# A hybrid decoder step: output weights loaded in place, the norm weight spread by TensorE, the gate exponents moved

## The chip, the core and the metric

The kernel runs on one core of a Trainium2 chip. The metric is the device time of one execution in microseconds (us). Engines are named as the profile names them: PE is TensorE (PEld its weight loads), DVE is VectorE, ACT is ScalarE, POOL is GpSimd, and SP is SyncE, which here only issues DMAs; SPq is its queue.

## The reference

One layer for a prompt of 1024 tokens and 8 samples of 8 tokens (64 more rows). `x` is normalised, projected by `w_in` to 24 blocks of 128 columns and a narrow block of gates, goes through two groups of heads side by side, and then through `w_out` and a SwiGLU feed-forward block.

```
hn   = rmsnorm(x, norm1);  proj = hn @ w_in
xr, yr, qkv, z, (b, a) = split(proj)
# group 1, RG-LRU (512 channels)
xc   = causal_conv(xr);  gr, gi = sigmoid(blocks(xc) @ wa), sigmoid(blocks(xc) @ wi)
h    = linear scan over time of (a = exp(-8 gr softplus(-lam)), u = sqrt(1-a^2) gi xc)
rg   = gelu(yr) * h
# group 2, gated delta rule (4 heads of 128), chunks of 64 tokens
q,k,v = silu(causal_conv(qkv)), q and k normalised
beta = sigmoid(b);  g = -exp(A_log) * softplus(a + dt_bias)
per chunk: (I + tril(beta k k' decay)) [u w] = beta [v, k exp(gc)]
   v_new = u - w S;  o = q S + (q k' decay) v_new;  S = S exp(g_last) + k_tail' v_new
y = x + [rg, norm(o) * silu(z)] @ w_out;  y = y + down(silu(gate(hn2)) * up(hn2)); final rmsnorm
```
The prompt starts with S = 0. The samples have states of their own, from DRAM.

## The kernel before

**Products.** Matrices are split in a high and a low part, and every product with a weight is made of three matmuls: high by high (L87), low by high (L88), high by low (L89). So each weight block of 128 columns (8 x 128 x 128 values, 512 KB) is loaded as `w_raw`, copied to `w_hi` by ACT (L744, `split_next`), and subtracted to `w_lo` by DVE (L917, `split_w`), while PE works at the block before. Two buffers take turns. Tokens go in nine tiles of 128 (the ninth is the 64 sample rows), which PE turns (L511, `transposes`), and matmuls run over three groups of 364, 364 and 360 tokens. A block is 72 matmuls.

**Start.** `first_consts` loads a table of exponents, the norm weight (already spread over 128 partitions, 512 KB) and the identity; x and the first weights go through the same SP queue. Per tile ACT squares, POOL takes the root (`norm_tile`), DVE multiplies (`xn`, L902), PE turns, ACT and DVE evacuate (`ht_hi`, `ht_lo`). PE turns four tiles, then mixes `early` products of the first blocks with the transposes of later tiles. POOL makes the first two low parts (`low_first`) between the roots.

**Order of the blocks.** Tiles 0 to 7 are the RG group (two for each 128 channels j), `TQ` = 8 to 19 are q, k and v, `TZ` = 20 to 23 are z. While j is projected, ACT does the gates of j - 1 (`rg_tile`: Tanh, Exp, Sqrt over rows of 1112), DVE convolves (`rg_convolve`) and scans, POOL copies the history into `rb_x` and counts `rg_hist`. In `rg_tile(1)` ACT runs `gate_exponents`, the exponentials of the gated delta rule's decays, after which POOL's `gate_decays` can go on; its order is `rg_tile(0)`, `rg_tile(1)`, `gate_decays`, `rg_tile(2)`, `rg_tile(3)`. From QKV tile 2 on PE also makes the decays, key products (`kp`) and triangular systems of the chunks between the groups of a tile.

**SP's queue** is written out by hand: stores of finished tiles, scratch tables, and weight loads (`load_w`), two tiles ahead. On this queue transfers land in the order of issue.

**z and output weights.** ACT's `z(j)` waits for two output-weight tiles (`wo_raw`, two buffers), copies them to `wo_hi` (L877), then evacuates z (L885, L886). DVE makes `wo_lo`. SP loads a pair as the pair before has been used.

**Sample stage and chunks.** `mixer_block` first treats the samples (PE L1605: their states by their keys, 64 small matmuls), whose inputs come by DMA through SP after the last z store, then loops over the eight pairs of chunks: `solve` (L1506), `key_state` (L1493), `query_state` (L1516), new state. The output projection of each chunk runs between. After that the feed-forward block is PE work to the end.

Of the kernel before, what the change touches and what calls it, by code (L numbers as in the profile page):

```python
# [15 lines left out]
ALU = mybir.AluOpType  # L16
# [83 lines left out]
def build(nc, i, o, scratch):  # L100
# [30 lines left out]
    wo_hi = B("wo_hi", [P, KT, D], F32R)  # L131
    wo_lo = B("wo_lo", [P, KT, D], F32R)
# [70 lines left out]
def input_block(nc, i, o, scratch, psum, B, k):  # L203

    cst, cs, ident, ht_hi, ht_lo, normw = (k[n] for n in ("cst", "cs", "ident", "ht_hi", "ht_lo", "normw"))
    wo_hi, wo_lo, samp_qkv, samp_z, samp_rg = (k[n] for n in ("wo_hi", "wo_lo", "samp_qkv", "samp_z", "samp_rg"))
    beta, g, edec, esamp, minus_half, eps_col, gnw = (
# [31 lines left out]
    squares_of_x = B("squares_of_x", [P, D])  # L239
    before_rb = B.at  # L240
# [13 lines left out]
    wo_raw = [B(f"wo_raw{s}", [P, D]) for s in range(2)]  # L254
# [23 lines left out]
    ssq, root, xn_done = S("in_ssq"), S("in_root"), S("xn_done")  # L278
    xt_done, ht_hi_done, xt_free = S("xt_done"), S("ht_hi_done"), S("xt_free")
# [21 lines left out]
    first_consts = ((k["expo"][:, :], i["expo"]), (normw[:, :], i["norm1"]), (ident, i["cst"][:, 0]))  # L301
# [18 lines left out]
    def wo_tile(j, s, n):  # L320

        return (4 * j + 2 * s + n + KT // 2) % KT
# [25 lines left out]
    def sync(eng):  # L348
# [61 lines left out]

        for t in range(QKV):
# [12 lines left out]
            if 5 <= t <= 8:  # L424
                c = 2 * (t - 5)
                store_pre(c)
                store_pre(c + 1)
                if t <= 6:
                    eng.wait_ge(gram, c + 2)
                    load_k(c + 4)  # L430
                    load_k(c + 5)
            if t == 8:
                for q in range(2):
                    eng.wait_ge(pre_out[q], 96 * NC // 2)
                eng.dma_start(acomp[:, :, :], scratch["a"].rearrange("c h b j i -> (c h b) j i")).then_inc(a_in, 16)
            if t == 9:
# [12 lines left out]
        def load_wo(j, s):  # L449
            for n in range(2):  # L450
                eng.wait_ge(wo_hi_done, 4 * j + 2 * s)
                eng.wait_ge(wo_lo_done, 4 * j + 2 * s)
                eng.dma_start(wo_raw[n][:, :], i["w_out"][wo_tile(j, s, n)]).then_inc(wo_in[n], 16)

# [3 lines left out]

        for s in range(2):
            load_wo(0, s)  # L460
            load_w(TZ + s, s)
        store_z(0, 0)
        eng.wait_ge(sol, SOL)
# [6 lines left out]
        store_z(0, 1)  # L470
        load_wo(1, 0)
# [5 lines left out]
        eng.wait_ge(d_out, 32)  # L477
        eng.wait_ge(cb_conv, 4 * QKV)
        for name, table in (("d", d_all), ("dt", d_turned)):
            eng.dma_start(table[:, :, :, :].rearrange("p c h i -> p (c h) i"),  # L480
                          scratch[name].rearrange("c h b j i -> (b j) (c h) i")).then_inc(d_ld, 16)
        load_wo(1, 1)
        eng.wait_ge(w_hi_done, TZ + H)
        eng.wait_ge(w_lo_done, TZ + H)
        for h in range(2):
            eng.dma_start(states[h], i["state_S"][h]).then_inc(ss_pre, 16)
        store_z(1, 0)
        eng.wait_ge(ss_pre, 32)
        eng.wait_ge(proj, 3 * (TZ + 3))
        for h in (2, 3):  # L490
            eng.dma_start(states[h], i["state_S"][h]).then_inc(ss_pre, 16)
# [4 lines left out]
        eng.dma_start(ue_all[:, :, 0:P], scratch["ue"][0].rearrange("p (w n) -> p w n", n=P)).then_inc(kq_ld, 16)  # L496
        store_z(1, 1)

    def tensor(eng):
# [43 lines left out]
        def early(first, last):  # L543

            for u in range(first, last):
                (t, n), f = EARLY[u // KT], u % KT
                if f == 0:
                    eng.wait_ge(w_hi_done, t + 1)
# [28 lines left out]
        for m in range(4):  # L577
            transposes(m)
        for m in range(4, MT):
            early(3 * (m - 4), 3 * (m - 3))  # L580
            transposes(m)
        early(3 * (MT - 4), 5 * KT)
# [1829 lines left out]
```

## Time and profile before

| | |
|---|---|
| median of 3 runs | 1407.17 us (1404.64 to 1408.01) |
| profiled execution | 1404.84 us, span of the trace 1403.1 us |
| mean granted clock of PE | 0.981 of full speed |
| PE busy | 1359.4 us (97%), 7764 matmuls |
| PEld busy | 1256.6 us (90%) |
| DVE, ACT, POOL busy | 632.9, 382.3, 153.1 us (45%, 27%, 11%) |
| DMA | 116.52 MB, mean 83 GB/s |
| HBM | 88.04 MB read, 27.78 MB written |

The execution's own time is 1.74 us above its span. In the page's 40 slices (35 us each) PE shows 9 tenths or more everywhere but in the first slice (6), in the tenth (7), where the sample stage falls, in the eleventh (8) and in the last (7); the granted clock is below 9 tenths in slices eleven (7) and twelve (6) alone.

### The profile page before, as it was taken

The numbers are of one execution on the slowest core, as the hardware profiler recorded it, in microseconds if no ns is written. First come the engines' busy times: TensorE is split into PE (matmuls) and PEld (weight loads), VectorE is DVE, ScalarE is ACT, GpSimd is POOL, SyncE is SP. The second block draws the span as 40 slices with busy tenths as digits, with TensorE's granted clock in tenths as the row PEclk, the third lists the DMA queues.
The fourth block names the chain that finished last, engine by engine and source line by source line (L and its number), as shares of the span: only waits on it lengthen the run. The fifth ranks groups of instructions, "written<-read, shape, count | busy, mean of one in ns | idle before, by whom it ended". The sixth has DMA issues, their size and how long they took to land.

```text
span 1403.1 us, 19430 instructions
## 1 busy us (share of the span) xinstructions
PE 1359.4 (97%) x7764; PEld 1256.6 (90%) x7764; DVE 632.9 (45%) x923; ACT 382.3 (27%) x766; POOL 153.1 (11%) x225
## 2 busy tenths in 40 slices
PE   6999999999789999999999999999999999999997
PEld 5889999999658888889999999998989898989896
DVE  6446646468345556543423333333342424242427
ACT  6457653323232223222121202020202020202013
POOL 4032034330021322200000000000000000000001
PEclk9999999999769999999999999999999999999999
DMA  6111122644854433344010101010101010100003
GB/s 207 55 50 49 60 75 96 197 130 157 235 163 128 136 113 119 107 178 160 30 61 30 60 30 60 30 60 30 60 30 60 30 60 30 60 30 30 0 0 127
DMA packets 77330, 116.52 MB, mean 83 GB/s; under 512 B 18912, under 2 KB 52640, under 8 KB 77280
## 3 DMA queue, kind: packets, MB, share of 16 engines
q1 hardware_dynamic: 77280, 115.84, 24.7%
q8 instruction: 32, 0.52, 0.2%
q14 instruction: 18, 0.15, 0.0%
HBM read 88.04 MB, written 27.78 MB: 83 GB/s over the span
## 4 chain that ended last, share of the span: by engine, by line
PE 54%; DVE 1%; issue 0%; ACT 0%; POOLq 0%; POOL 0%; ACTq 0%
PE bank L88 18%; PE bank L89 18%; PE bank L87 18%; PE bank L2198 1%; DVE acc L2306 1%; PE bank L2199 0%; PE bank L2196 0%; DVE gu_first_raw L2264 0%; DVE gu_raw L2264 0%; ACT gu_raw L2248 0%; DVE acc L2312 0%; DVE dn_raw L2310 0%; POOLq L2122 0%; POOL fstat L2325 0%; ACTq L2122 0%
## 5 line engine op out<-in xcount | busy, mean ns | idle before, releaser
L87 PE MATMUL bank<-ht_hi,w_hi 128*128 128x364 f32 (+1 forms) x576 | 195.7, 340 | 0.6 <-issue 0.6
L2276 DVE TENSOR_TENSOR hf<-sg,bank 128x364 f32<-128x364 f32 (+1 forms) x66 | 35.1, 532 | 344.0 <-PE bank L89 344.0
L88 PE MATMUL bank<-ht_lo,w_hi 128*128 128x364 f32 (+1 forms) x576 | 189.2, 328 | 0.0
L89 PE MATMUL bank<-ht_hi,w_lo 128*128 128x364 f32 (+1 forms) x576 | 188.9, 328 | 0.0
L87 PE MATMUL bank<-ht_hi,gu_first_hi 128*128 128x364 f32 (+1 forms) x528 | 174.1, 330 | 2.0 <-PEq L173 2.0
L89 PE MATMUL bank<-ht_hi,gu_first_lo 128*128 128x364 f32 (+1 forms) x528 | 174.1, 330 | 0.0
L88 PE MATMUL bank<-ht_lo,gu_first_hi 128*128 128x364 f32 (+1 forms) x528 | 174.1, 330 | 0.0
L88 PE MATMUL bank<-ht_lo,gu_hi 128*128 128x364 f32 (+1 forms) x528 | 172.9, 327 | 0.0
L89 PE MATMUL bank<-ht_hi,gu_lo 128*128 128x364 f32 (+1 forms) x528 | 172.6, 327 | 0.0
L87 PE MATMUL bank<-ht_hi,gu_hi 128*128 128x364 f32 (+1 forms) x528 | 172.3, 326 | 0.0
L2306 DVE TENSOR_TENSOR acc<-acc,bank 128x512 f32<-128x512 f32 x198 | 132.6, 685 | 85.6 <-PE bank L89 85.6
L89 PE MATMUL bank<-dn_hi,h_lo 128*128 128x512 f32 x352 | 137.2, 390 | 0.0
L88 PE MATMUL bank<-dn_lo,h_hi 128*128 128x512 f32 x352 | 137.1, 390 | 0.0
L87 PE MATMUL bank<-dn_hi,h_hi 128*128 128x512 f32 x352 | 136.9, 389 | 0.0
L2226 ACT ACTIVATE sg<-bank 128x364 f32<-128x364 f32 (+1 forms) x66 | 31.2, 473 | 354.6 <-PE bank L89 353.4
L87 PEld LDWEIGHTS bank<-ht_hi,w_hi 128*128 128x128 f32 x576 | 108.6, 188 | 4.1 <-issue 2.2
L88 PEld LDWEIGHTS bank<-ht_lo,w_hi 128*128 128x128 f32 x576 | 108.5, 188 | 2.4 <-issue 1.0
L89 PEld LDWEIGHTS bank<-ht_hi,w_lo 128*128 128x128 f32 x576 | 108.5, 188 | 0.0
L2228 ACT ACTIVATE h_hi<-hf 128x364 fp32r<-128x364 f32 (+1 forms) x66 | 33.5, 508 | 271.4 <-DVE hf L2276 271.4
L87 PEld LDWEIGHTS bank<-ht_hi,gu_first_hi 128*128 128x128 f32 x528 | 99.8, 189 | 2.6 <-issue 2.2
L88 PEld LDWEIGHTS bank<-ht_lo,gu_first_hi 128*128 128x128 f32 x528 | 99.7, 189 | 0.4
L89 PEld LDWEIGHTS bank<-ht_hi,gu_first_lo 128*128 128x128 f32 x528 | 99.8, 189 | 0.0
(287 smaller groups left out, 2154.7 us busy)
## 6 DMA issues: line engine op xcount, KB each, us to landing
w_raw<-in_w_in SPq DMA_DIRECT2D x24, 512.0 KB, 4.4
dn_raw<-in_w_down SPq DMA_DIRECT2D x22, 512.0 KB, 4.3
scratch_qkv<-cb_y SPq DMA_DIRECT2D x12, 512.0 KB, 2.7
gu_first_raw<-in_w_gate SPq DMA_DIRECT2D x11, 512.0 KB, 3.6
gu_first_raw<-in_w_up SPq DMA_DIRECT2D x11, 512.0 KB, 4.4
gu_raw<-in_w_gate SPq DMA_DIRECT2D x11, 512.0 KB, 3.6
gu_raw<-in_w_up SPq DMA_DIRECT2D x11, 512.0 KB, 4.4
xin<-in_x SPq DMA_DIRECT2D x8, 512.0 KB, 5.1
```

The costliest lines, as they stand in the source:

```text
L87: pe.matmul(out, w_hi, x_hi, start=start, stop=False)
L88: pe.matmul(out, w_hi, x_lo, start=False, stop=False)
L89: return pe.matmul(out, w_lo, x_hi, start=False, stop=stop)
L2198: eng.matmul(out[0:TS, :], h_hi[:, s, SEQ:T], dn_lo[:, s, cols], start=False, stop=False)
L2226: eng.activation(sg[b][:, 0:m], psum[2 * b][:, 0:m], ACT.Silu).then_inc(sg_done, 1)
L2228: eng.activation(h_hi[:, s, a:a + m], hf[b][:, 0:m], ACT.Copy).then_inc(h_hi_done, 1)
L2276: eng.tensor_tensor(hf[b][:, 0:m], sg[b][:, 0:m], psum[2 * b + 1][:, 0:m], ALU.mult).then_inc(hf_done, 1)
L2306: eng.tensor_tensor(part, part, psum[4 + 2 * (p % 2) + half][:, :], ALU.add).then_inc(acc_done, 1)
```

## The change

- **Start.** `norm1` arrives as one row of 4 KB. POOL sets a row of ones, PE spreads the weight with two matmuls of 512 columns into two banks (it waits for the constants first), and DVE copies it from there to `normw` before its first tile. `early` starts after three transposed tiles instead of four. `low_first` is cut into halves, one behind each of the roots 2 to 5.
- **RG stage.** `gate_exponents` is cut in two: beta and the arguments (`gate_arguments`) go behind the Tanh of `rb_t`, the exponentials behind the Exp of `rb_r`. ACT's `gate_rows_below` is spread differently over j = 2 and 3.
- **Loads.** `load_k` goes ahead of the two `store_pre` of its step. `wo_raw` is one buffer for all eight output-weight tiles, at the address of `wo_lo`, which is computed in place. The first four tiles are loaded at the end of QKV step t = 8, ahead of the `load_w` of step 9 (which brings the weights of QKV tile 11), the other four ahead of the last two `load_w`.
- **z.** ACT's `z` converts only the first four `wo_hi`, in `z(0)`, ahead of the evacuations; the last four are converted in the sample stage (`wo_high`), and DVE's `wo_low` stands there too. Sample states, tables and z stores change places in SP's order.
- **Chunks.** For t = 1, where the state is zero, `key_state` and `query_state` are left out; DVE copies `vp` to the right-hand side and sets that part of the output to zero.

```diff
@@ -129,6 +129,7 @@
...
+    wo_raw = Plan(nc, B.at)("wo_raw", [P, KT, D])
...
@@ -237,6 +239,8 @@
...
+    norm_row = B("norm_row", [1, D])
+    one_row = B("one_row", [1, P])
...
@@ -298,7 +302,7 @@
...
-    first_consts = ((k["expo"][:, :], i["expo"]), (normw[:, :], i["norm1"]), (ident, i["cst"][:, 0]))
+    first_consts = ((k["expo"][:, :], i["expo"]), (norm_row[:, :], i["norm1"]), (ident, i["cst"][:, 0]))
...
@@ -317,9 +321,9 @@
...
-    def wo_tile(j, s, n):
...
-        return (4 * j + 2 * s + n + KT // 2) % KT
+    def wo_tile(u, n):
...
+        return (2 * u + n + KT // 2) % KT
...
@@ -407,6 +411,11 @@
...
+        def load_wo(u):
+            for n in range(2):
+                f = wo_tile(u, n)
+                eng.dma_start(wo_raw[:, f, :], i["w_out"][f]).then_inc(wo_in[u // 2], 16)
...
@@ -423,16 +432,18 @@
...
-                store_pre(c)
-                store_pre(c + 1)
...
+                store_pre(c)
+                store_pre(c + 1)
...
+                for u in range(2):
+                    load_wo(u)
...
@@ -446,20 +457,20 @@
...
-        def load_wo(j, s):
-            for n in range(2):
-                eng.wait_ge(wo_hi_done, 4 * j + 2 * s)
-                eng.wait_ge(wo_lo_done, 4 * j + 2 * s)
-                eng.dma_start(wo_raw[n][:, :], i["w_out"][wo_tile(j, s, n)]).then_inc(wo_in[n], 16)
...
+        for u in (2, 3):
+            load_wo(u)
...
-            load_wo(0, s)
...
+        store_z(0, 1)
+        eng.wait_ge(w_hi_done, TZ + H)
+        eng.wait_ge(w_lo_done, TZ + H)
+        for h in range(2):
+            eng.dma_start(states[h], i["state_S"][h]).then_inc(ss_pre, 16)
...
@@ -467,33 +478,25 @@
...
-        store_z(0, 1)
-        load_wo(1, 0)
+        eng.wait_ge(d_out, 32)
+        eng.wait_ge(cb_conv, 4 * QKV)
+        for name, table in (("d", d_all), ("dt", d_turned)):
+            eng.dma_start(table[:, :, :, :].rearrange("p c h i -> p (c h) i"),
+                          scratch[name].rearrange("c h b j i -> (b j) (c h) i")).then_inc(d_ld, 16)
...
-        eng.wait_ge(d_out, 32)
-        eng.wait_ge(cb_conv, 4 * QKV)
-        for name, table in (("d", d_all), ("dt", d_turned)):
-            eng.dma_start(table[:, :, :, :].rearrange("p c h i -> p (c h) i"),
-                          scratch[name].rearrange("c h b j i -> (b j) (c h) i")).then_inc(d_ld, 16)
-        load_wo(1, 1)
-        eng.wait_ge(w_hi_done, TZ + H)
-        eng.wait_ge(w_lo_done, TZ + H)
-        for h in range(2):
-            eng.dma_start(states[h], i["state_S"][h]).then_inc(ss_pre, 16)
-        store_z(1, 0)
-        eng.wait_ge(ss_pre, 32)
-        eng.wait_ge(proj, 3 * (TZ + 3))
-        for h in (2, 3):
-            eng.dma_start(states[h], i["state_S"][h]).then_inc(ss_pre, 16)
...
+        eng.wait_ge(ss_pre, 32)
+        for h in (2, 3):
+            eng.dma_start(states[h], i["state_S"][h]).then_inc(ss_pre, 16)
+        store_z(1, 0)
...
@@ -545,6 +548,7 @@
...
+                    eng.wait_ge(norm_set, 3)
...
@@ -574,12 +578,17 @@
...
-        for m in range(4):
+        eng.wait_ge(norm_set, 1)
+        for half in range(2):
+            mm = eng.matmul(psum[half][:, :], one_row[:, :], norm_row[:, half * BANK:(half + 1) * BANK],
+                            start=True, stop=True)
+        mm.then_inc(norm_mm, 1)
+        for m in range(3):
...
-        for m in range(4, MT):
-            early(3 * (m - 4), 3 * (m - 3))
+        for m in range(3, MT):
+            early(3 * (m - 3), 3 * (m - 2))
...
-        early(3 * (MT - 4), 5 * KT)
+        early(3 * (MT - 3), 5 * KT)
...
@@ -730,13 +739,16 @@
...
+            eng.wait_ge(exp_done, 2)
+            eng.activation(e, e, ACT.Exp, scale=-1.0)
+            eng.activation(alog[:, 0:H], alog[:, 0:H], ACT.Exp).then_inc(exp_done, 1)
...
+        def gate_arguments():
...
+            x, e, relu = (sp[:, m, 0:MT * H] for m in (0, 1, 5))
...
-            eng.wait_ge(exp_done, 2)
-            eng.activation(e, e, ACT.Exp, scale=-1.0)
-            eng.activation(alog[:, 0:H], alog[:, 0:H], ACT.Exp).then_inc(exp_done, 1)
-            eng.activation(beta[:, :, :], graw[:, :, 0:H], ACT.Sigmoid)
...
@@ -767,8 +779,8 @@
...
-            if j >= 2:
-                gate_rows_below(*((0, 12), (20, 32))[j - 2])
+            if j == 3:
+                gate_rows_below(16, 28)
...
@@ -777,12 +789,10 @@
...
-                if j >= 2 and n == 1:
-                    gate_rows_below(*((12, 20), (32, MT * H))[j - 2])
+                if j == 3 and n == 1:
+                    gate_rows_below(28, MT * H)
...
-            if isinstance(j, int) and j == 1:
-                gate_exponents()
...
@@ -795,9 +805,16 @@
...
+            if j == 1:
+                eng.activation(beta[:, :, :], graw[:, :, 0:H], ACT.Sigmoid)
+                gate_arguments()
...
+            if j == 1:
+                gate_exponents()
...
+            if j == 2:
+                gate_rows_below(0, 16)
...
@@ -864,19 +881,13 @@
...
-        def z(j, prefetch):
+        def z(j):
...
-                for n in range(2):
-                    eng.wait_ge(wo_in[n], 16 * (2 * j + s + 1))
-                    if j == 0:
-                        for q in range(2):
-                            eng.wait_ge(pre_out[q], 96 * NC // 2)
-                    if j == 1:
-                        eng.wait_ge(d_out, 32)
-                        eng.wait_ge(d8_out, 16)
-                    eng.activation(wo_hi[:, wo_tile(j, s, n), :], wo_raw[n][:, :],
-                                   ACT.Copy).then_inc(wo_hi_done, 1)
...
+                    for n in range(2):
+                        eng.wait_ge(wo_in[0], 64)
+                        f = wo_tile(s, n)
+                        eng.activation(wo_hi[:, f, :], wo_raw[:, f, :], ACT.Copy).then_inc(wo_hi_done, 1)
...
@@ -885,11 +896,11 @@
...
-                if prefetch:
-                    split_next(TZ + 2 * j + s, s, TZ // 2 + j + 2)
...
-        z(0, True)
-        z(1, False)
+                if j == 0:
+                    split_next(TZ + s, s, TZ // 2 + 2)
...
+        z(0)
+        z(1)
...
@@ -1080,26 +1095,22 @@
...
-        def z(j):
-            for s in range(2):
-                for n in range(2):
-                    eng.wait_ge(wo_hi_done, 4 * j + 2 * s + n + 1)
-                    eng.tensor_tensor(wo_lo[:, wo_tile(j, s, n), :], wo_raw[n][:, :],
-                                      f32(wo_hi[:, wo_tile(j, s, n), :]),
-                                      ALU.subtract).then_inc(wo_lo_done, 1)
-                if j == 0:
-                    split_w(TZ + s + 2, s)
-                    for c in range(*((20, 26), (26, BL - 1))[s]):
-                        eliminate(xt, acomp, xtmp, BL, c, sol)
...
-        z(0)
+        for s in range(2):
+            for n in range(2):
+                f = wo_tile(s, n)
+                eng.wait_ge(wo_hi_done, 2 * s + n + 1)
+                eng.tensor_tensor(wo_lo[:, f, :], wo_raw[:, f, :], f32(wo_hi[:, f, :]),
+                                  ALU.subtract).then_inc(wo_lo_done, 1)
+            split_w(TZ + s + 2, s)
+            for c in range(*((20, 26), (26, BL - 1))[s]):
+                eliminate(xt, acomp, xtmp, BL, c, sol)
...
-        z(1)
...
+        eng.memset(one_row[:, :], 1.0).then_inc(norm_set, 1)
...
@@ -1111,15 +1122,17 @@
...
-        def low_first(t):
+        def low_first(t, half):
+            at = slice(half * KT // 2, (half + 1) * KT // 2)
...
-            eng.tensor_tensor(w_lo[t][:, :, :], w_raw[t][:, :, :], f32(w_hi[t][:, :, :]),
-                              ALU.subtract).then_inc(w_lo_done, 1)
+            ins = eng.tensor_tensor(w_lo[t][:, at, :], w_raw[t][:, at, :], f32(w_hi[t][:, at, :]), ALU.subtract)
+            if half:
+                ins.then_inc(w_lo_done, 1)
...
-            if m in (2, 4):
-                low_first(m // 2 - 1)
+            if 2 <= m <= 5:
+                low_first(m // 2 - 1, m % 2)
...
@@ -1336,6 +1351,10 @@
...
+    def old_after(t):
...
+        return max(t, 1)
...
@@ -1383,7 +1402,6 @@
...
-        eng.wait_ge(wo_lo_done, KT)
...
@@ -1510,8 +1528,6 @@
...
-            if t == 1:
-                eng.wait_ge(m_["o_done"], 1)
...
@@ -1519,6 +1535,8 @@
...
+            if t == 1:
+                eng.wait_ge(m_["sq_q"], 1)
...
@@ -1562,6 +1580,7 @@
...
+                        eng.wait_ge(wo_lo_done, KT)
...
@@ -1626,7 +1645,8 @@
...
-            key_state(t)
+            if t >= 2:
+                key_state(t)
...
@@ -1636,7 +1656,8 @@
...
-            query_state(t)
+            if t >= 2:
+                query_state(t)
...
@@ -1743,10 +1764,20 @@
...
+        def wo_high(u):
+            eng.wait_ge(wo_in[1], 64)
+            for n in range(2):
+                f = wo_tile(u, n)
+                eng.activation(wo_hi[:, f, :], wo_raw[:, f, :], ACT.Copy).then_inc(wo_hi_done, 1)
...
+        eng.wait_ge(d_out, 32)
+        eng.wait_ge(d8_out, 16)
+        wo_high(2)
...
+        wo_high(3)
...
@@ -1817,9 +1847,12 @@
...
-            eng.wait_ge(m_["tmp_mm"], t + 1)
...
+            if t == 1:
+                eng.tensor_copy(rhs[:, :, :], vp[:, :, :]).then_inc(m_["rhs_done"], 1)
+                return
+            eng.wait_ge(m_["tmp_mm"], old_after(t))
...
@@ -1829,9 +1862,11 @@
...
-            eng.wait_ge(m_["o1_mm"], t + 1)
...
+                eng.memset(o_[1][:, :, :], 0.0).then_inc(m_["o_done"], 1)
+                return
+            eng.wait_ge(m_["o1_mm"], old_after(t))
...
@@ -1929,9 +1964,18 @@
...
+        def wo_low(u):
+            for n in range(2):
+                f = wo_tile(u, n)
+                eng.wait_ge(wo_hi_done, 2 * u + n + 1)
+                eng.tensor_tensor(wo_lo[:, f, :], wo_raw[:, f, :], f32(wo_hi[:, f, :]),
+                                  ALU.subtract).then_inc(wo_lo_done, 1)
...
+        wo_low(2)
+        wo_low(3)
...
@@ -2345,7 +2389,8 @@
...
-    for n, s in (("norm1", f("norm1")[0]), ("norm2", f("norm2")[0]), ("norm3", f("final_norm"))):
+    i["norm1"] = f("norm1")
+    for n, s in (("norm2", f("norm2")[0]), ("norm3", f("final_norm"))):
...
```

## Rows read from the trace of the kernel before

**Rows 1.** The waits of PE: who waited <- for whom: us in all, times, longest one.
```profile
PE bank L1430 <- ACT samp_z L886: 9.6, 1, 9.6
PE bank L635 <- DMA kp<-scratch_qkv: 2.8, 2, 1.9
PE bank L574 <- ACT rb_r L791: 2.7, 1, 2.7
```
**Rows 2.** Timeline of the start, engines POOL, DVE and PE: start, us, engine, line.
```profile
6.98 0.19 POOL L1110 TENSOR_TENSOR in_stat<-in_stat,expo 128x1 f32<-128x1 f32 x1 [6.54 <-DMA cst<-in_cst]
...
7.90 1.28 DVE L902 SCALAR_TENSOR_TENSOR xn<-xin,in_stat,normw 128x1024 f32<-128x1024 f32 x1 [7.90 <-POOL in_stat L1112]
...
12.91 1.29 DVE L910 TENSOR_TENSOR ht_lo<-bank,ht_hi 128x512 fp32r<-128x512 f32 x2 [0.85 <-ACT ht_hi L696]
...
19.77 1.97 PE L511 MATMUL bank<-cst,xn 128*128 128x128 f32 x8 [2.35 <-DVE xn L902]
21.39 0.65 PE L87 MATMUL bank<-ht_hi,w_hi 128*128 128x364 f32 x1
```
**Rows 3.** Timeline, two later instructions of PE and DVE, for their durations.
```profile
410.92 3.75 PE L1534 MATMUL bank<-kq_all,kt 64*128 64x512 f32 x4 [0.50 <-DVE s_state L1868]
...
431.45 0.69 DVE L1837 TENSOR_TENSOR o<-bank,edec 128x512 f32<-128x512 f32 x1 [1.58 <-PE bank L1516]
```
**Rows 4.** Timeline around the RG tiles, engines ACT, POOL, DVE and PE.
```profile
91.73 0.19 ACT L738 ACTIVATE alog<-alog 128x4 f32<-128x4 f32 x1
...
102.44 1.32 ACT L799 ACTIVATE rb_r<-rb_r,rg_now 128x1112 f32<-128x1112 f32 x1
...
109.71 2.36 POOL L1167 COPY rb_x<-hist_rg 128x24 f32<-128x24 f32 x1
...
112.27 0.17 DVE L982 COPY rg_now<-rg_calc 128x4 f32<-128x4 f32 x1 [0.20 <-DVE rb_h L1003]
...
117.36 1.22 DVE L917 TENSOR_TENSOR w_lo<-w_raw,w_hi 128x1024 fp32r<-128x1024 f32 x1
...
119.90 1.41 PE L574 MATMUL bank<-rb_xc,rg_w 128*128 128x372 f32 x4
```
**Rows 5.** Timeline around QKV tile 11, engines SP's queue, ACT and PE.
```profile
299.24 0.38 SPq L374 DMA_DIRECT2D w_raw<-in_w_in  x1
...
303.61 1.06 ACT L744 ACTIVATE w_hi<-w_raw 128x1024 fp32r<-128x1024 f32 x1 [9.02 <-DMA w_raw<-in_w_in]
...
306.61 0.33 PE L87 MATMUL bank<-ht_hi,w_hi 128*128 128x364 f32 x1
```
**Rows 6.** Timeline of ACT at the last z tile.
```profile
374.36 1.06 ACT L877 ACTIVATE wo_hi<-wo_raw 128x1024 fp32r<-128x1024 f32 x1 [6.70 <-DMA wo_raw<-in_w_out]
375.65 1.06 ACT L877 ACTIVATE wo_hi<-wo_raw 128x1024 fp32r<-128x1024 f32 x1 [0.23 <-DMA wo_raw<-in_w_out]
...
377.62 0.23 ACT L886 ACTIVATE samp_z<-bank 128x64 f32<-128x64 f32 x1
```
**Rows 7.** Timeline of the sample stage, engines SP's queue, POOL and PE.
```profile
381.06 2.67 SPq L457 DMA_DIRECT2D scratch_z<-cb_y  x1
...
389.22 1.26 POOL L2001 TENSOR_TENSOR d<-cst,d_turned 128x512 f32<-128x512 f32 x1 [33.14 <-DMA scratch_z<-cb_y]
...
398.58 1.08 PE L1506 MATMUL bank<-rhs,ts 64*64 64x128 f32 x8
...
420.43 2.07 PE L1493 MATMUL bank<-state,kq_all 128*128 128x128 f32 x8
```
**Rows 8.** Windows of 1 us: PE, PEld, DVE, ACT, POOL busy (count), granted clock, DMA share, GB/s.
```profile
371.00:372.00 1.00, 0.00 (x0) 0.00 (x0) 0.00 (x0) 0.00 (x0) 0.00 (x0) 0.50 1.52 188
...
398.00:399.00 1.00, 1.00 (x8) 0.83 (x9) 0.32 (x1) 0.00 (x0) 0.00 (x0) 1.00 1.16 289
...
424.00:425.00 1.00, 1.00 (x6) 1.00 (x5) 0.85 (x3) 0.42 (x1) 0.00 (x0) 0.53 0.10 29
```

More of the change, by code:

```diff
@@ L206, in input_block @@
     wo_hi, wo_lo, samp_qkv, samp_z, samp_rg = (k[n] for n in ("wo_hi", "wo_lo", "samp_qkv", "samp_z", "samp_rg"))
+    wo_raw = k["wo_raw"]
     beta, g, edec, esamp, minus_half, eps_col, gnw = (
@@ L253, in input_block @@
     cb_y = [B(f"cb_y{s}", [P, W]) for s in range(2)]
-    wo_raw = [B(f"wo_raw{s}", [P, D]) for s in range(2)]
     us = B("us", [TS, H, TS])
@@ L278, in input_block @@
     ssq, root, xn_done = S("in_ssq"), S("in_root"), S("xn_done")
+    norm_mm, norm_set = S("norm_mm"), S("norm_set")
     xt_done, ht_hi_done, xt_free = S("xt_done"), S("ht_hi_done"), S("xt_free")
@@ L918, in split_w @@
                               ALU.subtract).then_inc(w_lo_done, 1)
+        eng.wait_ge(norm_mm, 1)
+        for half in range(2):
+            eng.tensor_copy(normw[:, half * BANK:(half + 1) * BANK], psum[half][:, :]).then_inc(norm_set, 1)
+        eng.wait_ge(norm_set, 3)
         norm_tile(0)
@@ L1252, in mixer_block @@
     wo_hi, wo_lo, samp_qkv, samp_z, samp_rg = (k[n] for n in ("wo_hi", "wo_lo", "samp_qkv", "samp_z", "samp_rg"))
+    wo_raw = k["wo_raw"]
     edec, esamp, expo, gnw, ft, sv, ne = (k[n] for n in ("edec", "esamp", "expo", "gnw", "ft", "sv", "ne"))
@@ L1258, in mixer_block @@
     d_all, d_turned, kq_all, ue_all = (before[n] for n in ("d_all", "d_turned", "kq_all", "ue_all"))
-    d_ld, ss_pre, kq_ld, ts_in, st_out, z_out, evac_done, proj, wo_lo_done = (
-        before[n] for n in ("d_ld", "ss_pre", "kq_ld", "ts_in", "st_out", "z_out", "evac_done", "proj", "wo_lo_done"))
+    d_ld, ss_pre, kq_ld, ts_in, st_out, z_out, evac_done, proj, d_out, d8_out = (
+        before[n] for n in ("d_ld", "ss_pre", "kq_ld", "ts_in", "st_out", "z_out", "evac_done", "proj", "d_out", "d8_out"))
+    wo_in, wo_hi_done, wo_lo_done, wo_tile = (before[n] for n in ("wo_in", "wo_hi_done", "wo_lo_done", "wo_tile"))
     TILES = 2 * R + QKV + H
@@ L1788, in vector @@
         eng.wait_ge(z_out[0], 16 * H // 2)
-        eng.wait_ge(wo_lo_done, KT)
         eng.tensor_scalar(gscale[:, :], gnw[:, :], P ** -0.5, None, ALU.mult)
@@ L1848, in update_state @@
             eng.wait_ge(m_["ds_mm"], ds_after(t))
-            eng.wait_ge(m_["o1_mm"], t + 1)
+            eng.wait_ge(m_["o1_mm"], old_after(t))
             for h in range(H):
```

## The prediction, made before the changed kernel ran

> **What bounds the kernel now.** I read four views in this order: the page's shares, the waits of PE, the timeline around each wait, and windows of 1 us for the granted clock. The shares say that PE is busy for 97% of the span and the next engine, DVE, for 45%: only what makes PE wait, what adds or removes PE work, and what lowers PE's clock can move the end. Three of PE's waits touch the change: 9.6 us at the last z tile for ACT, 2.8 us in two waits for `kp` loads, 2.7 us for ACT's Tanh [rows 1]. The edits can win at most these 15.1 us, what the sample stage gains by starting earlier, and the matmuls left out. The windows show what a wait costs besides: it lowers the clock. At 371 us, in the 9.6 us wait, the granted clock is 0.50 of full, the lower of the two levels (1.2 and 2.4 GHz), and at the end of the sample stage, where PE works from 420.43 on, it is still 0.53 at 424 [rows 7, 8].
>
> **Start.** The norm weight's 512 KB leave the queue ahead of the identity. Two loads of 512 KB that ACT waited for one after the other came 375.65 - 374.36 = 1.29 us apart [rows 6], so the constants are there at 6.98 - 1.3 = 5.7 instead of 6.98 [rows 2]. The nearest row for fp32 matmuls of 512 columns is 3.75 us, for two of the code that the trace counts as four [rows 3]; at that price the two new ones end at 9.5. DVE's copy of 128 x 512 out of a bank takes 0.69 [rows 3]; two of them end at 10.9, and the first `xn` begins then and not at 7.90 [rows 2]: 3.0 later. But one tile less stands before the first product. The first `ht_lo` came 5.0 behind the first `xn` [rows 2], so at 15.9; it, two `xn` and two more `ht_lo` of 1.29 take until 22.4 and PE would begin there. If ACT, no longer busy with other things when the first transposes end, lets the first `ht_lo` go 1.5 earlier, it is 20.9. Middle 21.7, against 21.39. Then the transposes of tile 3, 1.97 us at low clock [rows 2], which filled idle time, stand in the way of products, at about 1.3 between the low and the full clock. Together **+1.6**, bounds 20.9 - 21.39 + 1.0 = +0.5 and 22.4 - 21.39 + 2.0 = +3.0.
>
> **Exponentials moved.** ACT's exponentials stood ahead of the Tanh of `rb_r`, for which PE waited. With them behind it that wait goes: **-2.7** [rows 1]. What is late next: POOL's `gate_decays` waits for the last of them, which ended at 91.92 [rows 4]. It now comes behind the Exp of `rb_r`, which ended at 103.76 and moves up by the 2.7: 101.1, and with beta, the arguments and two exponentials (0.19 the last [rows 4]) at most 0.8 more, so 101.9. POOL's work is 10 us late. Behind `gate_decays` in POOL's order is `rg_tile(2)`, whose first instruction, the history copy, began at 109.71 with no idle before it and took until 112.07 [rows 4]: 20.1 us from the end of the exponentials. Part of that was slow while DVE worked (the copy took 2.36 during a scan). I take 16.7 us instead: the copy ends at 118.6. Queued behind it is DVE's `rg_convolve(2)`, which began at 112.27, and behind that on DVE the `w_lo` of tile 6, which ended at 118.58, 6.3 after [rows 4]. Now 118.6 + 6.3 = 124.9. PE took up tile 6 at 119.90 [rows 4], would now do so at 117.2, and waits for that `w_lo`: **+7.7**. If POOL keeps its 20.1 it is +11.1; if the work after the exponentials took only 13 us it would be +4.0. A wait of that length also costs clock: the 9.6 us wait had the clock at 0.50, and in the row of 420.43 and the window of 424 PE works for at least 4 us before full clock is granted [rows 7, 8]. Half of 4 us is lost: **+2.0**, bounds 0 and twice that.
>
> **kp loads ahead of the stores.** They are late now because two `store_pre` are ahead of them on the queue. Moved past them, the 2.8 of [rows 1] go: **-2.8**. The stores are late by the loads, but their readers come tiles later; with that cover gone at most the same 2.8 would come back.
>
> **Output weights in step 8.** Four loads of 512 KB go ahead of the load that was issued at 299.24. ACT waited 9.02 us for that one, converted it at 303.61, and PE began the tile at 306.61 [rows 5]. Between 303.61 and 306.61 lie ACT's 1.06 and DVE's 1.22 [rows 4, 5], so the slack is 0.7. Four times 1.29 is 5.2, less 0.7 is 4.5. At the 289 GB/s of the window at 398 [rows 8] four take 7.3, less 0.7 is 6.6. I take **+5.0**, with bounds 0 (if PE's tile before is itself late by the other stalls, or the queue does not hold it back) and 6.6, and the clock after it **+1.8**.
>
> **z and sample stage.** ACT waited 6.70 and 0.23 us for output weights ahead of the last evacuation and spent 2 x 1.06 on them [rows 6]: 9.05. Without them `samp_z`, which ended at 377.85, ends at 368.8, and the 9.6 us wait of PE [rows 1] goes. But four output-weight loads, not two, now stand ahead of the last two `load_w`, which makes a z tile late by up to 2 x 1.29; I take 1.6. The last z store then leaves at 370.4 and not at 381.06. It landed 8.2 later, when POOL, which waited for it, went on at 389.22, and `solve` followed 9.4 behind at 398.58 [rows 7]. The queue holds as many transfers as before, now pressed into less time, so I give the landing 11 us instead of 8.2: 381.4, and `solve` at 391.0: **-7.6**, bounds -10 (as fast a landing as before) and 0 (see the rivals). The conversions of the last four output weights, 4 x 1.06 on ACT and 4 x 1.22 on DVE, go into that stage, where both engines wait for transfers; without that cover they cost at most their 4.9. A colder start of the sample chain: **+1.8**, bounds 0 and 4.7, the latter the half of 9.4.
>
> The windows show the clock at 1.00 from 398 on, right behind transposes and 16-column matmuls [rows 8]. The Trainium skill ("TensorE: Matmul & The Clock Gate", section "Part 4: PE-mode transpose") says that transposes don't count as busy for the clock. By the row the clock is back while the stage is made of little else; by the rule it would stay low through the stage, a rival below.
>
> **Zero state.** Eight `key_state` matmuls took 2.07 at low clock at 420.43 [rows 7]; eight `query_state` matmuls of the same size at full clock take about 1.0, as `solve` 1.08 [rows 7]. Both go: **-2.9**, bounds -2 and -3.1. The copies that DVE does instead (0.69 [rows 3]) stand where it evacuated.
>
> **Sum.** 1.6 - 2.7 + 7.7 + 2.0 - 2.8 + 5.0 + 1.8 - 7.6 + 1.8 - 2.9 = +3.9. The profiled execution took 1404.84 us, so 1408.7; its own kernel's median lies 2.3 above it at 1407.17. Against that median the forecast is **1411.1 us**, slower by a little under 0.3%, which is about what a measurement of this kernel can tell from no change (4.2 us: 1403.0 to 1411.4).
>
> **Rivals.**
> 1. *The exponentials' new place costs nothing* (the other side). If POOL is through with the copy before about 111 us, the convolution's work stays hidden. That is 9 us for `gate_decays` instead of the 17 or 20 of [rows 4]; or DVE's part must come free. For it speaks that DVE's scan ends earlier by 2.7; against it that the copy began without a gap. Without the 7.7 and the 2.0: 1401.4, faster. Point of decision: the copy's end at 118.6 must be before 110.9.
> 2. *The output weights of step 8 hold nothing back*, because PE reaches tile 11 late through the other waits or transfers overlap. Against it: ACT waited for that load already, and slack is 0.7 [rows 5]. Without 6.8: 1404.3, same.
> 3. *The sample stage gains nothing*, because the transfers that it needs (states, tables, the z stores, `v_in`) end no earlier: the queue's bytes are the same and 188 to 289 GB/s move in that stretch [rows 8]. Then `solve` stays at 398.58: +7.6, 1418.7, slower.
> 4. *It gains more*: a landing as fast as before and no loss of clock, -2.4 - 1.8: 1406.9, same.
> 5. *Clock by the rule on transposes*: if the stage from `solve` at 391.0 stays low, matmuls of [rows 7] such as `solve` (1.08 at full clock) and its followers lose about 3 more: 1414, slower. The rule is the Trainium skill's, named above.
>
> **Chances.** The forecast 0.37, rival 1 0.16, 2 0.13, 3 0.12, 4 0.12, 5 0.10. The forecast's own bounds (start -1.1 to +1.4, POOL -3.7 to +3.4, loads -0.5 to +1.6) give 1406 to 1416, and lie on both sides of the 0.3% line, more above than below. Slower: 0.22 of the forecast, 0.12, 0.10: 0.44. Same: 0.15 of the forecast, 0.10 of rival 2, 0.04 of rival 4: 0.29. Faster: rival 1 with 0.16, the rest of 2 and 4, 0.11: 0.27. The range that leaves out 2 in 10 reaches from below rival 1, 1398, to 1420 above rival 3; its ends are where two rivals come together.
>
> **What would show it.** In the changed kernel's profile: PE's waits hold a new one of 4 to 11 us before tile 6 (released by DVE's `w_lo`, with POOL's history copy ending near 118), a new one of 4 to 7 us near 305 released through ACT by `w_raw`, none for `kp`, and none of 9.6 for `samp_z`; the last z store leaves before 372, and `solve` starts between 389 and 393 plus what came before it. I am wrong if the first new wait is absent, if PE arrives at tile 11 with its weights there, or if `solve` moves by less than 4 us.

## The result, and the profile after

The changed kernel takes 1415.35 us (median of 4 runs, 1413.23 to 1415.87), the kernel before 1405.91 beside it (4 runs); the ratio is 1.0063 with a 95% interval of 1.0038 to 1.0088. It is slower by some 9 us. The profiled execution took 1413.23 us (span 1411.5), 8.4 more than that of before. The forecast was slower by 3.9: the direction is right and the time lies in the range, but the loss is about twice the forecast one. (In the page of the kernel before, the slices in which PE is low are the eleventh and the twelfth, the same two in which the clock is low, and not the tenth and the eleventh.)

The waits of PE in the changed kernel, in the columns of [rows 1]:

```profile
PE bank L578 <- DVE w_lo L928: 9.1, 1, 9.1
PE bank L87 <- issue: 8.0, 2, 6.6
PE bank L1624 <- DMA s_state<-in_state_S: 5.7, 1, 5.7
...
PE bank L87 <- DVE ht_lo L921: 3.5, 1, 3.5
...
PE bank L644 <- DVE up L1049: 1.9, 2, 1.3
PE bank L659 <- DVE up L1049: 0.6, 1, 0.6
```

The three waits of [rows 1] are gone. In their place stand both forecast ones (9.1 before RG tile 6; 6.6 before QKV tile 11, which the view puts down to no engine), 2.5 us for DVE's `up`, for which the forecast had only an upper bound (2.8) and no term, and inside the sample stage one for sample states, which was not forecast.

The start, as in [rows 2]. The spreading takes 3.78, DVE's copies 1.29; the first `xn` begins at 10.50 (forecast 10.9) and the first product at 21.91 (forecast 21.7):

```profile
5.28 3.78 PE L583 MATMUL bank<-norm_row,one_row 1*128 1x512 f32 x4 [5.28 <-DMA cst<-in_cst]
...
9.17 1.29 DVE L933 COPY normw<-bank 128x512 f32<-128x512 f32 x2 [9.17 <-PE bank L583]
10.50 2.48 DVE L913 SCALAR_TENSOR_TENSOR xn<-xin,in_stat,normw 128x1024 f32<-128x1024 f32 x2
...
21.91 0.64 PE L87 MATMUL bank<-ht_hi,w_hi 128*128 128x364 f32 x1 [3.53 <-DVE ht_lo L921]
```

The RG tiles, as in [rows 4], in the order ACT, POOL, DVE, PE. Reading down, each row is released by the one above: the last exponential ends at 105.01, POOL's power operation alone takes 6.15, its history copy comes at 121.14, DVE's convolution directly after it, `w_lo` ends at 127.84, PE goes on at 128.37. A table load of 1.28 us that was not in the forecast stands ahead of beta, between the Tanh and the Exp of `rb_r`; in the kernel before, beta's load stood at 91.93, in front of the Tanh:

```profile
100.39 1.28 ACT L809 ACT_TABLE_LOAD   x1
101.68 0.23 ACT L809 ACTIVATE beta<-graw 128x36 f32<-128x36 f32 x1
...
104.82 0.19 ACT L744 ACTIVATE alog<-alog 128x4 f32<-128x4 f32 x1
...
105.59 6.15 POOL L1156 TENSOR_TENSOR sp<-sp,expo 128x36 f32<-128x36 f32 x1
...
121.14 0.20 POOL L1180 COPY rb_x<-hist_rg 128x24 f32<-128x24 f32 x1
...
121.54 0.17 DVE L997 COPY rg_now<-rg_calc 128x4 f32<-128x4 f32 x1 [8.25 <-POOL rb_x L1180]
...
126.62 1.22 DVE L928 TENSOR_TENSOR w_lo<-w_raw,w_hi 128x1024 fp32r<-128x1024 f32 x1
...
128.37 2.22 PE L578 MATMUL bank<-rb_xc,rg_w 128*128 128x372 f32 x3 [9.07 <-DVE w_lo L928]
```

The clock over that wait, in the columns of [rows 8]: half from within the wait until about 133.3 us, 4.9 us of work at half clock, so 2.4 lost.

```profile
124.00:127.00 3.00, 0.00 (x0) 0.00 (x0) 2.96 (x3) 0.00 (x0) 0.23 (x1) 0.50 0.00 0
...
132.00:133.00 1.00, 1.00 (x5) 1.00 (x4) 0.00 (x0) 0.00 (x0) 0.00 (x0) 0.50 0.00 0
133.00:134.00 1.00, 1.00 (x6) 0.88 (x5) 0.00 (x0) 0.00 (x0) 0.00 (x0) 0.83 0.00 0
```

QKV tile 11, as in [rows 5]: the four output-weight loads stand 2.0 us of issue ahead of the weight load, and ACT waits 16.36 us for it instead of 9.02:

```profile
312.12 1.90 SPq L418 DMA_DIRECT2D wo_raw<-in_w_out  x4
314.12 0.52 SPq L378 DMA_DIRECT2D w_raw<-in_w_in  x1
...
322.04 1.06 ACT L756 ACTIVATE w_hi<-w_raw 128x1024 fp32r<-128x1024 f32 x1 [16.36 <-DMA w_raw<-in_w_in]
...
324.46 0.64 PE L87 MATMUL bank<-ht_hi,w_hi 128*128 128x364 f32 x1 [6.60 <-issue]
```

The sample stage, as in [rows 7]. PE enters it at 387.29 (before: 367.14) and reaches `solve` at 410.57, after 23.3 us instead of 31.4. Of these, waits of PE are 6.2 us instead of 10.3, and its work takes 17.1 instead of 21.2:

```profile
390.00 1.82 SPq L498 DMA_DIRECT2D s_state<-in_state_S  x2
391.87 0.91 SPq L462 DMA_DIRECT2D scratch_z<-cb_y  x2
...
387.29 1.47 PE L1448 MATMUL bank<-cst,samp_qkv 128*64 128x128 f32 x12
...
398.88 7.01 PE L1624 MATMUL bank<-samp_qkv,s_state 128*128 128x16 f32 x32 [5.68 <-DMA s_state<-in_state_S]
...
410.57 1.08 PE L1524 MATMUL bank<-rhs,ts 64*64 64x128 f32 x8 [0.22 <-DVE rhs L1857]
```

The same stretch of PE in the kernel before. Between the 9.6 us wait and `solve` PE is idle for 0.71 us only:

```profile
377.91 1.06 PE L1430 MATMUL bank<-cst,samp_qkv 128*64 128x128 f32 x4 [9.56 <-ACT samp_z L886]
...
379.95 13.84 PE L1605 MATMUL bank<-samp_qkv,s_state 128*128 128x16 f32 x64
...
397.99 0.66 PE L1430 MATMUL bank<-cst,v_in 128*128 128x128 f32 x4 [0.71 <-DMA v_in<-scratch_qkv]
```

How late the same work is in the two profiled executions: first product +0.5 (21.91 against 21.39), tile 6 +8.5 (128.37 against 119.90), QKV tile 11 +17.9 (324.46 against 306.61), `solve` +12.0 (410.57 against 398.58), end of the span +8.4.

### The profile page after: what moved, and what is told of

Same layout as the page of the kernel before. It is cut to its first block, busy times and chain, and to the rows that moved or that the text cites. A ratio compares the mean times of both kernels' runs of the same rounds, so it can differ in the third digit from the quotient of the medians.

```text
span 1411.5 us, 19396 instructions
## 1 busy us (share of the span) xinstructions
PE 1359.5 (96%) x7752; PEld 1253.9 (89%) x7752; DVE 633.0 (45%) x922; ACT 380.1 (27%) x765; POOL 153.0 (11%) x228
## 4 chain that ended last, share of the span: by engine, by line
PE 54%; DVE 1%; issue 0%; ACT 0%; POOLq 0%; POOL 0%; ACTq 0%
PE bank L88 18%; PE bank L87 18%; PE bank L89 18%; PE bank L2242 1%; DVE acc L2350 1%; PE bank L2243 0%; PE bank L2240 0%; DVE gu_first_raw L2308 0%; DVE gu_raw L2308 0%; ACT gu_raw L2292 0%; DVE acc L2356 0%; DVE dn_raw L2354 0%; POOLq L2166 0%; POOL fstat L2369 0%; ACTq L2166 0%
```

## The experiments

Each kernel was run 12 times (the last two 6 times) and is compared with the kernel before, run beside it on the same chip; the median of that was 1404.51 us for the first four kernels, 1405.82 for the next four, 1404.73 for the last three. The intervals in brackets are 95% intervals. 0.1% is 1.4 us.

**History copy first.** Only the order on POOL:

```
         rg_tile(1)
+        rg_tile(2)'s history copy
         gate_decays()
         eng.memset(ts[:, :, :], 0.0).then_inc(ts_zero, 1)
-        rg_tile(2)
+        rg_tile(2)'s state copies
```

> The changed kernel with one thing moved: POOL copies the history of RG tile 2 ahead of the decays instead of behind them. Theory A (the 9.1 us wait of PE before tile 6 comes from POOL's order alone): the wait is gone and the clock does not fall after it (about 3 us), so 12 us less than the changed kernel: near 1403 us, ratio to the kernel before 0.998. Rival (another input of the convolution, or ACT's later square root, is as late): a wait of 5 us or more stays before tile 6, time near 1410 to 1415.

Measured: 1404.8 us, ratio 0.9999 (0.9982 to 1.0016). In its waits only 1.1 us is left of the 9.1, now for ACT, while tile 11's is still there:

```profile
PE bank L87 <- issue: 7.0, 2, 5.5
...
PE bank L578 <- ACT rb_gy L794: 1.1, 1, 1.1
```

So, with the exponentials in their new place, it is POOL's order that makes the wait; one moved copy of 0.2 us takes back as much as the whole change loses. Against the changed kernel's ratio that is 0.64%, 9 us, where the wait and its clock come to 11.5; 1.1 of it is left.

**Exponentials back in front of the Tanh**, in the changed kernel (the code in short):

```
+            if j == 1:
+                gate_arguments(); gate_exponents(); beta
             split_next(2 * j + 1, 1, j + 2)
...
-            if j == 1: beta, gate_arguments()   # behind rb_t
-            if j == 1: gate_exponents()         # behind rb_r
```

> The changed kernel with ACT's exponentials back in front of the Tanh of RG tile 1. Theory A: the 9.1 us wait before tile 6 and its clock go, the 2.7 us wait before the gates of tile 4 returns: 9 to 10 us less than the changed kernel, near 1406 us, ratio to the kernel before 1.000. Rival (the wait before tile 6 is due to something else of the change): still above 1410 us.

Measured: 1408.78 us, ratio 1.0017 (0.9998 to 1.0035). The wait before tile 6 is gone and the old one is back, 2.7 us:

```profile
PE bank L578 <- ACT rb_r L805: 2.7, 1, 2.7
```

The rival falls. By time the gain is 6.5 us against the 9 to 10 expected, within what the two intervals allow.

**Output weights behind step 9's load**, on top of the history copy first:

```
             if t >= 2:
                 load_w(TQ + t, s)
+            if t == 9:
+                for u in range(2):
+                    load_wo(u)
...
-                for u in range(2):      # was at the end of t == 8
-                    load_wo(u)
```

> The kernel with the history copy first, and the first four loads of output weights put behind the weight load of QKV step 9 instead of ahead of it. Theory B (those four loads, 5 to 6 us of the queue, are what makes tile 11 wait 6.6 us): that wait goes with 1.4 us of clock, 8 us less than the kernel with the history copy first: near 1395 us, ratio 0.992. Rival (the queue is full anyway and the wait only moves to the next weight load or to the z tiles): less than 2 us gained.

Measured: 1400.93 us, ratio 0.9965 (0.9946 to 0.9983); against the history copy first (1404.8) 3.9 us less and not 8. Of the wait of 5.5 at tile 11 1.5 is left, but 0.9 appears at the first z tile, and the one at the third z tile grows from 1.5 to 2.8 (its load is behind the other four output weights, untouched here):

```profile
PE bank L87 <- issue: 5.2, 3, 2.8
```

Theory and rival each have a part: the loads did hold tile 11 back, and half of the gain was given back by the next loads on the same queue.

**Zero state left out**, alone in the kernel before (`key_state` and `query_state` only for t >= 2, DVE's copy and memset for t = 1).

> The kernel before with one part of the change alone: the products with the zero state left out for the first prompt chunk. Prediction's step: 2.9 us less, 1403 us, ratio 0.998, with 16 matmuls fewer. Rival (they stood where PE otherwise waits for DVE or for the clock): under 1 us.

Measured: 1400.53 us, ratio 0.9967 (0.995 to 0.9984): 4.6 us less, interval 2.2 to 7.0; the trace has 16 matmuls fewer and is 2.2 us shorter. The step holds. In this trace the waits for `kp`, which this edit doesn't touch, are 1.7 us and not 2.8: that term, too, was one execution's figure.

**kp loads ahead**, alone in the kernel before:

```
+                if t <= 6:
+                    eng.wait_ge(gram, c + 2)
+                    load_k(c + 4)
+                    load_k(c + 5)
                 store_pre(c)
                 store_pre(c + 1)
-                (the same lines)
```

> The kernel before with one part of the change alone: the kp loads ahead of the two store_pre of their step. Prediction's step: both waits for kp go, 2.8 us less, ratio 0.998. Theory C, from the changed kernel's waits (2.5 us for DVE's up, which waits until the stores have emptied its buffer): the kp waits go and waits for up of 2 to 2.5 us take their place, so within 1 us of the kernel before, ratio 1.000.

Measured: 1410.24 us, ratio 1.0028 (1.001 to 1.0046): slower by 4 us (1.4 to 6.5), which neither expected. In its waits the kp waits are gone and `up` takes their place:

```profile
PE bank L635 <- DVE up L1034: 2.2, 2, 1.5
...
PE bank L87 <- issue: 1.8, 3, 1.0
...
PE bank L650 <- DVE up L1034: 0.6, 1, 0.6
```

DVE's `up` needs its buffer stored by the `store_pre` of the pair before. The waits of `up` that end with that store, in the kernel before and here (all its waits together: 29.0 and 32.2):

```profile
DVE up L1034 <- DMA scratch_a<-up: 4.1, 3, 1.5
...
DVE up L1034 <- DMA scratch_a<-up: 19.6, 5, 7.8
```

The stores are the ones that the loads now stand in front of, and what follows them on the queue is late too: 1.0 us of the 1.8 is at QKV tile 11. By the trace (span 1405.6 against 1403.1) the edit gives back all of its 2.8 and 2.5 us more.

**The new start alone**, in the kernel before (row of the norm weight, two matmuls, two copies, three tiles, halves).

> The kernel before with the new start alone: norm weight as one row spread by PE, three tiles before the first products, low parts in halves. Prediction's step: 1.6 us more. Theory D, from the changed kernel's trace (first product 0.5 later, tile 3's last evacuation 2.2 later): 2 us more, ratio 1.0015, first product near 22 us. Rival (the smaller load frees the queue and the start gains): 1 us less or better.

Measured: 1410.34 us, ratio 1.0033 (1.0016 to 1.005): 4.6 us more, interval 2.2 to 7.0. The first product is at 21.88 and the gates of tile 4 at 97.60 instead of 94.92: 2.7 late. The profiled execution is 5.6 us longer, and most of what lies beyond the 2.7 is clock. It fell at 83 to 87 us, with PE busy all the time, about 1 us behind 18 matmuls of 8 columns (80.3 to 82.5), and again after the 2.7 us wait, which before left it at 1.00. Neither fall is the new start's own. The first stands in 7 of the 13 traces, and two of these have the start of the kernel before; of the six traces with the 2.7 us wait, three have the second. The last row is of the zero state left out, whose program is that of the kernel before up to the chunks. The rows have PE's busy time (count), clock, DMA share, GB/s:

```profile
80.00:85.00 5.00, 5.00 (x32) 0.82 0.00 0
85.00:90.00 5.00, 5.00 (x28) 0.84 0.25 105
95.00:100.00 5.00, 2.40 (x5) 0.68 0.02 3
100.00:105.00 5.00, 5.00 (x17) 0.63 0.01 2
...
80.00:85.00 5.00, 5.00 (x22) 0.66 0.15 61
```

What the start costs is better read from all traces: the first gate products of tile 4, ahead of that wait, begin at 89.31 to 89.74 in the four with the start of before and at 91.52 to 92.94 in the eight with the new one.

**Three tiles and halves, norm weight as before:**

> The kernel before with three tiles before the first products and the low parts in halves, but the norm weight loaded as before, 512 KB. If the spreading by PE and DVE is what costs at the start (theory D), this one starts its products at 21 us or before and is within 1 us of the kernel before, on either side; if the order of tiles and halves costs, it is 2 us more, like the new start as a whole.

Measured: 1406.64 us, ratio 1.0013 (0.9996 to 1.0031). First product at 21.39, exactly where it was, and not at 21 or before; gates of tile 4 at 96.54, 1.6 late. So the order of tiles already costs 1.6 in this trace. The 1.1 more of the trace above holds a fall of the clock that this one doesn't have; the first gate products of tile 4 are at 90.93 here, so by the range above the spreading adds 0.6 to 2.0. By time the two are not told apart from this alone (the intervals overlap).

**Sample states early**, on top of the output weights behind step 9's load:

```
+        eng.wait_ge(ss_pre, 32)
+        eng.wait_ge(proj, 3 * (TZ + 3))
+        for h in (2, 3):
+            eng.dma_start(states[h], i["state_S"][h]).then_inc(ss_pre, 16)
         eng.wait_ge(sol8, SOL8)
...
-        (the two loads, behind the kq and ue loads)
```

> The kernel with history copy first and output weights behind step 9's load, and SP loads the third and fourth sample state as soon as the z tile before the last is through, ahead of the small loads. Theory E (the wait of 5 us for these states in the sample stage is what keeps the stage from gaining more): that wait goes, solve comes 3 to 5 us earlier, ratio to the kernel before near 0.993. Rival (the last z stores and the conversions of output weights in that stage are as late): wait gone, solve within 1.5 us of where it was, no gain.

Measured: 1399.69 us, ratio 0.9953 (0.9936 to 0.997), 0.12% less than without, inside the intervals. The wait for the states is gone, and `solve` at 395.24 is 3.6 earlier, but next late is ACT:

```profile
392.54 1.92 PE L1638 MATMUL bank<-cst,on 128*64 128x128 f32 x8 [3.61 <-ACT on L1788]
...
395.24 1.97 PE L1530 MATMUL bank<-rhs,ts 64*64 64x128 f32 x8
```

Theory E holds for the place of `solve`; in the time most of it is within the noise. The trace tells why: without the early states the clock is back at 1.00 from 398.5 on; with them the stage, now earlier, runs at half until about 400.7, and five microseconds behind `solve` only 1.1 of the 3.6 are left.

**Conversions at the end of the z tiles**, on top of that (`wo_high(2)`, `wo_high(3)` behind `z(1)` on ACT, `wo_low` likewise on DVE):

> The kernel with the states early, and the last four output-weight conversions put back on ACT and DVE at the end of the z tiles, ahead of the sample stage. Theory F (with the states early the stage waits 3.6 us for ACT, whose conversions stand in front of the evacuation, and DVE's stand in front of the keys): that wait goes, solve comes 2 to 4 us earlier, ratio near 0.993. Rival (the last z store's landing sets the stage now): wait moves to the store, under 1 us.

Measured: 1400.17 us, ratio 0.9966 (0.9947 to 0.9985). ACT's wait is gone, `solve` comes at 393.35, 18.0 us behind PE's entry instead of 20.7, and next late is the load of `v_in`, behind the z stores (1.4 us). The profiled span fell by 2.9 (1398.1 to 1395.2), the median did not. Inconclusive by time.

**kp behind the stores, second four output weights behind the weight loads**, on top of that:

> As the kernel with the conversions early, with the kp loads behind the stores again (2.5 us of waits for up go, up to 2.8 us of waits for kp return, and the stores are on time) and the second four output-weight loads behind the last two weight loads (the z tile's 2.3 us wait goes). Sum 2 to 4 us less than it: ratio near 0.990. Rival (the loads moved behind land too late for their conversions, or kp waits return in full): no gain.

Measured: 1392.04 us, ratio 0.9901 (0.9875 to 0.9928), 8 us less than the conversions at the end of the z tiles, twice what was expected. Its waits for `up` and at the z tile are gone; one kp wait of 2.0 is back. The profiled execution doesn't show the 8: at 1395.27 it is 3.2 above the median and only 1.8 below the profiled one without these two edits. PE is 6.0 ahead at the third z tile and has lost that again by 406 us, as the clock is at half from 374 to 418. What makes up the 8 beyond these 6.0 is not shown.

**The same with the old start:**

> The same with the start of the kernel before (norm weight loaded whole, four tiles first). Theory D (the new start costs 2 to 5 us): 2 to 5 us less than with the new start, ratio 0.987 to 0.989, near 1389 us. Rival (its cost was chance of the clock in the runs of the start alone): within 1 us of it.

Measured: 1389.09 us, ratio 0.9883 (0.9857 to 0.9909): 2.95 us less than with the new start, in theory D's range, though these two intervals overlap and the rival isn't excluded by time. In the traces the first gate products of tile 4 begin 2.9 earlier (89.74 against 92.60), as theory D has it. Beside the start's, few waits of PE are left up to `solve`; the longest is one for kp:

```profile
118.59 1.51 PE L576 MATMUL bank<-rb_xc,rg_w 128*128 128x372 f32 x4 [1.07 <-ACT rb_gy L787]
...
254.56 1.66 PE L637 MATMUL bank<-cst,kp 128*128 128x128 f32 x8 [1.91 <-DMA kp<-scratch_qkv]
383.33 1.12 PE L1451 MATMUL bank<-cst,v_in 128*128 128x128 f32 x4 [0.64 <-DMA v_in<-scratch_qkv]
```

This version is 1.2% faster than the kernel before and 1.8% faster than the changed one.

## Why the prediction was right in direction and half in size

- **Start, +1.6.** +0.5 at the first product, as forecast (21.7 against 21.91), and 2.2 at the last evacuation of tile 3 (91.72 against 89.50): inside the bounds, 0.6 more. Alone, the edit cost 4.6 us; the part of its trace over 2.7 was mostly clock, which fell in that execution and falls in traces with the old start too. By the ranges of all traces the new start costs 1.8 to 3.6, so the 1.6 lies below what they show.
- **Exponentials, -2.7 + 7.7 + 2.0.** The mechanism is the one forecast, shown by the history copy first. The wait is 9.1 and the clock 2.4. The mis-sized term is the moment at which POOL may start: 101.9 was forecast, 105.0 came. The Tanhs moved up by only 0.8 net (the start is 2.2 late and they wait for gate matmuls), and beta's table load of 1.28 now stood between Tanh and Exp. POOL's work to the copy's end was put at 16.7 and took 16.3. Rival 1 is refuted in this order; one moved copy makes it true.
- **kp, -2.8.** Wrong in this step: "their readers come tiles later". What counted was no reader but the buffer's next writer, DVE's `up`, one step later. Up waits of 2.5 took the place of the 2.8, within the 2.8 that the forecast allowed and put at nothing in its sum; alone the edit costs 4 us.
- **Step 8, +5.0 + 1.8.** 6.6 us of wait, the upper bound, and the clock at half for 3.5 us (324.5 to 328), 1.8 lost. Rival 2 fell; its sign is borne out by 3.9 us of gain when the loads move.
- **z and sample stage, -7.6 + 1.8.** `solve` against PE's entry is 8.2 earlier, and PE's entry 0.85 later for the z tile: -7.3, against a net forecast of -5.8. That the first term is so near (-8.2 against -7.6) is luck, as the path was another. The forecast had `solve` follow the landing of the last z store; but in the kernel before PE idles only 0.71 us between the 9.6 us wait and `solve`, for `v_in`, so what stood in front of `solve` was PE's own work at half clock, 13.84 us of it the small matmuls. About 4.1 of the 8.2 are waits (6.2 us instead of 10.3), and 4.1 are faster work (17.1 instead of 21.2), as PE came in without the long wait and had 1.00 until 392.7: the clock gave where the forecast had it cost 1.8. (The forecast's own steps, 381.4 + 9.4, also give 390.8 and not 391.0.) Rival 3 fell. What set `solve` in the changed kernel were the sample states first, then the conversions that the change put there: the cover claimed for them, waiting time of ACT and DVE, was not there once the states came early, as the states and the conversions early showed.
- **Clock in the stage.** Rival 5 fell for this kernel: the window at 410 has 1.00 right behind transposes, though from 393 to 409 the stage was at half. In the fastest version it ran at half from 371 to about 415, `solve` included, so what the rows of one kernel show here does not carry over to the next.

```profile
410.00:415.00 5.00, 4.78 (x37) 3.95 (x36) 4.48 (x6) 4.59 (x20) 1.86 (x1) 1.00 0.24 68
```

- **Zero state, -2.9.** The matmuls went: `key_state` gives 2.1, `query_state` 0.9, as forecast. In between 1.2 is lost, as the clock stays low longer (the next `solve` is 10.8 late at 438.46, after 9.7 at 432.14). Alone it is 4.6 us, with 2.2 as its lower end; the 2.9 lies inside.

The sum, redone with what was measured up to the output projection: +2.2 (start) - 3.0 (net of the old waits up to tile 6) + 9.1 + 2.4 - 2.8 + 2.5 + 6.6 + 1.8 + 0.9 - 8.2 - 1.8 = 9.7, against 9.9 seen there (442.08 against 432.14 for the same products). The span's +8.4 is 1.5 less: after the same 2.0 us wait ahead of the feed-forward block the clock fell before and did not fall after, as the last section shows. Of the 4.5 us between forecast and profile, 2.5 are the `up` waits, 1.8 the wait and clock at tile 6, 1.6 the wait at tile 11; the rest is smaller and of either sign.

## What to carry to other kernels

When work moves later on one engine, look for the next instruction in the order of the engine that waits for it: a copy of 0.2 us queued behind the moved chain decided 9 us here, and moving the copy took them back. A load put ahead of a store on one queue delays the next writer of the stored buffer as well as the readers; a load put ahead of a load needs slack for its whole size, and moving it back helps only as far as the next load has slack. Work put where an engine waits is covered only as long as that wait lasts; if the change shortens the wait, cost the work again. Before building a chain of releases in front of an instruction, look whether its engine idles there at all: in front of `solve` PE had idled 0.71 us, and a landing 9.4 us ahead of it was no cause.

## What the runs showed of the hardware

A wait of about 2 us at PE lowers the granted clock in one execution and not in another. Ahead of the feed-forward block PE is idle for 2.0 us in both kernels. In the kernel before the clock then fell:

```profile
615.00:620.00 5.00, 4.11 (x15) 4.14 (x16) 2.40 (x4) 0.98 (x2) 0.00 (x0) 0.66 0.65 207
```

and in the changed one it did not:

```profile
625.00:630.00 5.00, 4.18 (x25) 4.21 (x26) 2.33 (x4) 0.98 (x2) 0.00 (x0) 1.00 0.61 215
```

The difference, about 1.5 us, is of the size of several terms here, so one trace alone does not price a short wait. The 2.7 us wait ahead of the gates of tile 4 is the same in six traces, and the clock fell after it in three; three of the six are of the same program up to there, and one of these three has the fall.

And the clock can fall without any wait. It did between 80 and 88 us in 7 of the 13 traces, about 1 us behind 18 matmuls of 8 columns that took 2 us; in the other six the same matmuls left it at 1.00. And it did in the sample stage: in the fastest version PE enters it at 366.01 with no gap, does 12 transposes and 8 matmuls of 64 columns, from 368.02 on matmuls of 16 columns, and goes from 1.00 to half clock at 371, busy all the time (first two rows). In seven of the eight kernels with the changed z stage the clock fell while these small matmuls ran; in the changed kernel itself that was at 392.7, before its 5.7 us wait (last row).

```profile
365.00:370.00 5.00, 5.00 (x46) 4.66 (x44) 2.28 (x3) 3.79 (x6) 0.00 (x0) 1.00 0.69 119
370.00:375.00 5.00, 5.00 (x30) 5.00 (x29) 3.06 (x6) 1.31 (x8) 0.00 (x0) 0.60 1.08 358
...
392.00:393.00 1.00, 1.00 (x10) 1.00 (x9) 0.00 (x0) 0.00 (x0) 0.00 (x0) 0.87 1.16 312
```

The Trainium skill ("TensorE: Matmul & The Clock Gate", section "Part 4: PE-mode transpose") says that a transpose doesn't count as busy for the clock in the same way. The sample stage has transposes ahead of the fall, but between 80 and 88 us there are none near it. Which of its small matmuls and transposes bring the clock down in the sample stage was not tried.
